# The first norm's factor and bias in the copies of the turned rows, the last norm on the vector engine, and the first tile turned early

### What is the reference?

```python
def layer_norm(x, g, b, eps=LN_EPS):
    mu = xf.mean(-1, keepdims=True)
    var = jnp.square(xf - mu).mean(-1, keepdims=True)
    return ((xf - mu) * lax.rsqrt(var + eps)).astype(x.dtype) * g + b

def run(x, states):
    x = layer_norm(x, ln0_g, ln0_b)
    mix, new_st = mixer_block(x, *st, w_in[l], ...)   # p = x @ w_in; ...; [h_a, h_b] @ w_out
    x = layer_norm(ALPHA * x + mix, ln1_g[l], ln1_b[l])
    x = layer_norm(ALPHA * x + moe(x, w_router, ...), ln2_g[l], ln2_b[l])
```

### What does the change do?

At the start the tiles are normalised without factor and bias, one tile after the other, and turned; the copies to xT multiply by the factor and add the bias as values per partition (ln_cols, turned from rows ln_rows), four of a tile's eight blocks on ScalarE (xt_low) and four on VectorE (xt_high). The factor and bias for the kept rows are loaded later and applied by VectorE (x_kept), three tiles ahead of the gate rows and two behind them. In the middle the four decay matmuls are spread among the steps Z, U and O of the sample tile; tile 0 of hg is turned before the sample's state update and copied before ScalarE's step G; mix(0) uses banks 4 and 5. At the end the last norm is two scalar_tensor_tensor instructions of VectorE, with neither ScalarE's affine step nor GpSimd's addition.

```diff
@@ -130,6 +130,7 @@
         ln_g = arena[:, arr_off(arr):arr_off(arr) + D]
         ln_b = arena[:, arr_off(arr) + D:arr_off(arr) + 2 * D]
         x = hg
+        ln_rows, ln_cols = outs[0:16, 0, :], outs[:, 1, 0:16]
 
 
         t1 = Region(KEEP, T1)
@@ -327,8 +328,8 @@
                 src = dr["x_prompt"][0, 128 * i:128 * i + 128, :] if i < PT else dr["x_sample"].rearrange("b t d -> (b t) d")
                 sp.dma_start(x[0:rows(i), i, :], src).then_inc(x_loaded[i], 16)
                 if i == 0:
-                    for ap, name in ((ln_g, "ln0_g"), (ln_b, "ln0_b")):
-                        sp.dma_start(ap, brow(dr[name], D)).then_inc(q_["ln0_loaded"], 16)
+                    for v, name in ((0, "ln0_g"), (1, "ln0_b")):
+                        sp.dma_start(ln_rows[8 * v:8 * v + 8], flat(dr[name], KD)).then_inc(x_loaded[1], 16)
             for n in range(SLOTS):
                 if n >= NW:
 
@@ -341,6 +342,8 @@
                     for i in range(TILES):
                         sp.dma_start(dr["x_kept"][128 * i:128 * i + rows(i), :], x[0:rows(i), i, :]).then_inc(q_["x_kept"], 16)
                 if n == 1:
+                    for ap, name in ((ln_g, "ln0_g"), (ln_b, "ln0_b")):
+                        sp.dma_start(ap, brow(dr[name], D)).then_inc(q_["ln0_loaded"], 16)
                     sp.dma_start(w2a2[0:64, :], dr["w2"][0]).then_inc(q_["gn_loaded"], 16)
                     sp.dma_start(w2a2[64:128, :], dr["a2"][0]).then_inc(q_["gn_loaded"], 16)
                     sp.dma_start(g2w, dr["g2"][0]).then_inc(q_["gn_loaded"], 16)
@@ -650,10 +653,6 @@
                 n = rows(i)
                 for dst, ix_ in zip(ya[i], (slotAu, slotBu)):
                     pool.indirect_dma_start(out=dst[0:n], out_offset=None, in_=dr["y_slots"], in_offset=bass.IndirectOffsetOnAxis(ap=ix_[0:n, i:i + 1], axis=0)).then_inc(ya_loaded[i], 16)
-            for i in range(TILES):
-                n = rows(i)
-                pool.wait_ge(q_["y_gained"], i + 1)
-                pool.tensor_tensor(xln[0:n, i, :], xln[0:n, i, :], l2b[0:n], ALU.add).then_inc(q_["y_ready"], 1)
 
         @block.scalar
         def _(act):
@@ -680,18 +679,24 @@
                 n = int(np.prod(src.shape)) // 128
                 act.dma_start(prow[at:at + n, :], flat(src, n)).then_inc(q_["hist_loaded"], 16)
 
-            act.wait_ge(q_["ln0_steps"], 2)
-            act.activation(rstd, mv[:, :, 1], ACT.Sqrt).then_inc(q_["x_std"], 1)
-            act.wait_ge(q_["ln0_steps"], 3)
+            def xt_low(i):
+                act.wait_ge(q_["x_turned"], i + 2)
+                act.wait_ge(q_["ln0_steps"], 2)
+                for k in range(4):
+                    v = bank[2 * (i % 2)][:, 128 * k:128 * k + rows(i)]
+                    ins = act.activation(xT[:, k, cols(i)], v, ACT.Identity, bias=ln_cols[:, 8 + k:9 + k], scale=ln_cols[:, k:k + 1])
+                ins.then_inc(q_["xt_ready"], 1)
+
             for i in range(TILES):
-                xi = x[0:rows(i), i, :]
-                act.activation(xi, xi, ACT.Identity, bias=mv[0:rows(i), i, 0:1], scale=rstd[0:rows(i), i:i + 1]).then_inc(q_["x_normed"], 1)
-            for i in range(TILES):
-                act.wait_ge(q_["x_turned"], i + 1)
-                for q in range(2):
-                    v = bank[2 * (i % 2) + q].rearrange("p (a b) -> p a b", a=4)[:, :, 0:rows(i)]
-                    ins = act.copy(xT[:, 4 * q:4 * q + 4, cols(i)], v)
-                ins.then_inc(q_["xt_ready"], 1)
+                n = rows(i)
+                xi = x[0:n, i, :]
+                act.wait_ge(q_["ln_moments"], i + 1)
+                act.activation(rstd[0:n, i:i + 1], mv[0:n, i, 1:2], ACT.Sqrt).then_inc(q_["ln_std"], 1)
+                if i:
+                    xt_low(i - 1)
+                act.wait_ge(q_["x_scaled"], i + 1)
+                act.activation(xi, xi, ACT.Identity, bias=mv[0:n, i, 0:1], scale=rstd[0:n, i:i + 1]).then_inc(q_["x_normed"], 1)
+            xt_low(PT)
 
             def to_raw(n):
                 k = raw_of(n)
@@ -874,6 +879,18 @@
                 if i:
                     act.wait_ge(q_["hb_done"], i)
                 act.copy(gate_b[0:rows(i)], bank[7][0:rows(i), :]).then_inc(q_["gate_read"], 1)
+
+            def h_copy(i):
+                n = rows(i)
+                at = (6, 6, 0)[i] if i < 3 else 4
+                act.wait_ge(q_["h_turned"], i + 1)
+                if i == 0:
+
+                    act.wait_ge(q_["o_projected"], TILES)
+                for q in range(2):
+                    v = bank[at + q].rearrange("p (a b) -> p a b", a=4)[:, :, 0:n]
+                    ins = act.copy(hT[q][:, :, cols(i)], v)
+                ins.then_inc(q_["ht_ready"], 1)
 
             for i in range(TILES):
                 act.wait_ge(q_["kt_turned"], i + 1)
@@ -920,24 +937,14 @@
             act.copy(zt, bank[6].rearrange("p (j v t) -> p j v t", j=NJ, v=2)).then_inc(q_["exps_done"], 1)
             recur(PT, "Z")
             recur(PT, "O")
+            h_copy(0)
             recur(PT, "G")
             gate_copy(PT)
 
 
 
-            def h_copy(i):
-                n = rows(i)
-                act.wait_ge(q_["h_turned"], i + 1)
-                if i == 0:
-
-                    act.wait_ge(q_["o_projected"], TILES)
-                for q in range(2):
-                    v = bank[(6 if i == 1 else 4) + q].rearrange("p (a b) -> p a b", a=4)[:, :, 0:n]
-                    ins = act.copy(hT[q][:, :, cols(i)], v)
-                ins.then_inc(q_["ht_ready"], 1)
-
             def row_std(stat, n):
-                act.wait_ge(q_["ln_moments"], stat)
+                act.wait_ge(q_["ln_moments"], TILES + stat)
                 act.activation(rstd[0:n, 0:1], mv[0:n, 0, 1:2], ACT.Sqrt).then_inc(q_["ln_std"], 1)
 
             def x1_copy(i):
@@ -948,7 +955,6 @@
                     ins = act.copy(x1T[:, 4 * q:4 * q + 4, cols(i)], v)
                 ins.then_inc(q_["x1_turned"], 1)
 
-            h_copy(0)
             h_copy(1)
             h_copy(2)
             row_std(1, rows(0))
@@ -1020,11 +1026,8 @@
                         act.activation(dhs[:, SEQ:N], bank[1][:, 0:NS], ACT.Silu).then_inc(q_["all_silu"], 1)
             for i in range(TILES):
                 n = rows(i)
-                act.wait_ge(q_["ln_moments"], TILES + i + 1)
+                act.wait_ge(q_["ln_moments"], 2 * TILES + i + 1)
                 act.activation(rstd[0:n, i:i + 1], mv[0:n, i, 1:2], ACT.Sqrt).then_inc(q_["ln_std"], 1)
-                act.wait_ge(q_["y_scales"], i + 1)
-                y = xln[0:n, i, :]
-                act.activation(y, y, ACT.Identity, bias=mv[0:n, i, 0:1], scale=rstd[0:n, i:i + 1]).then_inc(q_["y_normed"], 1)
         @block.vector
         def _(dve):
             step = [0]
@@ -1040,33 +1043,56 @@
             link(dve.memset(colg, 1.0))
             dve.memset(hg[64:128, PT, :], 0.0)
             st2 = st6
-            for i in range(TILES):
-                dve.wait_ge(x_loaded[i], 16)
+            def x_moments(i):
+                dve.wait_ge(x_loaded[i], 48 if i == 1 else 16)
                 n = rows(i)
                 for q in range(2):
                     ins = dve.bn_stats(out=st2[0:n, q, :], in_=x[0:n, i, 512 * q:512 * q + 512])
                 link(ins)
                 link(dve.bn_aggr(out=mv[0:n, i, :], in_=st2[0:n]))
-            link(dve.tensor_scalar(mv[:, :, 1], mv[:, :, 1], 1e-5, None, ALU.add))
-            dve.nop().then_inc(q_["ln0_steps"], 1)
-            dve.wait_ge(q_["x_std"], 1)
-            link(dve.reciprocal(rstd, rstd))
-
-            dve.scalar_tensor_tensor(out=mv[:, :, 0], in0=mv[:, :, 0], scalar=-1.0, in1=rstd, op0=ALU.mult, op1=ALU.mult).then_inc(q_["ln0_steps"], 1)
-            dve.wait_ge(q_["ln0_loaded"], 32)
-            for i in range(TILES):
+                dve.tensor_scalar(mv[0:n, i, 1:2], mv[0:n, i, 1:2], 1e-5, None, ALU.add).then_inc(q_["ln_moments"], 1)
+
+            def x_scales(i):
+                n = rows(i)
+                dve.wait_ge(q_["ln_std"], i + 1)
+                link(dve.reciprocal(rstd[0:n, i:i + 1], rstd[0:n, i:i + 1]))
+                dve.scalar_tensor_tensor(out=mv[0:n, i, 0:1], in0=mv[0:n, i, 0:1], scalar=-1.0, in1=rstd[0:n, i:i + 1], op0=ALU.mult, op1=ALU.mult).then_inc(q_["x_scaled"], 1)
+
+            def xt_high(i):
+                dve.wait_ge(q_["x_turned"], i + 2)
+                for k in range(4, KD):
+                    v = bank[2 * (i % 2) + 1][:, 128 * (k - 4):128 * (k - 4) + rows(i)]
+                    ins = dve.tensor_scalar(xT[:, k, cols(i)], v, ln_cols[:, k:k + 1], ln_cols[:, 8 + k:9 + k], ALU.mult, ALU.add)
+                ins.then_inc(q_["xt_high"], 1)
+
+            def x_kept(i):
                 n = rows(i)
                 xi = x[0:n, i, :]
-                dve.wait_ge(q_["x_normed"], i + 1)
+                dve.wait_ge(q_["ln0_loaded"], 32)
+                dve.wait_ge(q_["x_turned"], i + 2)
                 link(dve.tensor_tensor(xi, xi, ln_g[0:n], ALU.mult))
```

(127 more changed lines are left out.)

### What does the profiler show before the change?

How to read it: one execution, slowest core, us unless ns; L and a number is a source line. 1 busy time by engine, 2 the same in 40 slices (tenths; PEclk the granted TensorE clock), 3 DMA queues, 4 the chain that set the end, 5 groups by cost and what they waited for, 6 DMA issues and landing times.

```text
span 1062.6 us, 15960 instructions
## 1 busy us (share of the span) xinstructions
PE 901.4 (85%) x6605; PEld 590.3 (56%) x6605; DVE 425.1 (40%) x843; ACT 206.3 (19%) x470; POOL 168.7 (16%) x268
## 2 busy tenths in 40 slices
PE   1999999999989776888899899549999999999800
PEld 1678888888767545787786344524444444444300
DVE  6443445526647965455444434640000000000067
ACT  3221231322212321111102011101121112111011
POOL 8100000000348205120120000010000000000043
PEclk9899999999999676678858899669999999999955
DMA  9142222222100111100004700768999999999261
GB/s 253 33 149 60 60 60 60 60 60 61 41 19 24 43 43 31 40 1 2 1 1 164 211 40 33 297 239 333 382 397 385 389 413 394 416 394 420 89 201 69
DMA packets 74564, 169.16 MB, mean 159 GB/s; under 512 B 16684, under 2 KB 50064, under 8 KB 70160
## 3 DMA queue, kind: packets, MB, share of 16 engines
q1 hardware_dynamic: 61668, 145.64, 37.7%
q0 software_dynamic: 4496, 15.86, 4.9%
q10 hardware_dynamic: 8348, 6.93, 2.1%
HBM read 150.92 MB, written 17.50 MB: 158 GB/s over the span
## 4 chain that ended last, share of the span: by engine, by line
PE 76%; DVE 12%; issue 2%; ACT 2%; DMA 1%; POOL 1%; ACTq 0%; POOLq 0%; DVEq 0%
PE banks L1692 15%; PE banks L2114 11%; PE banks L1687 7%; PE banks L2110 6%; PE banks L2134 6%; PE banks L2039 5%; PE banks L2129 3%; DVE arena L1361 2%; PE banks L1696 1%; PE banks L2095 1%; PE banks L1884 1%; PE banks L1883 1%; PE banks L1874 1%; PE banks L2055 1%; DVE arena L1275 1%
## 5 line engine op out<-in xcount | busy, mean ns | idle before, releaser
L1692 PE MATMUL banks<-arena 128*128 128x288 f32 x704 | 175.5, 410 | 0.7 <-ACT arena L738 0.7
L1692 PEld LDWEIGHTS banks<-arena 128*128 128x128 f32 x704 | 134.0, 192 | 36.7 <-ACT arena L738 0.8
L2114 PE MATMUL banks<-arena 128*64 128x512 f32 x544 | 120.5, 596 | 0.0
L1571 DVE TENSOR_TENSOR arena<-arena,banks 128x128 f32<-128x128 f32 (+1 forms) x34 | 12.1, 355 | 269.6 <-ACT arena L985 269.6
L2114 PEld LDWEIGHTS banks<-arena 128*64 128x64 f32 x544 | 37.6, 137 | 74.9 <-issue 74.9
L1687 PE MATMUL banks<-arena 128*128 128x128 f32 (+1 forms) x640 | 74.0, 276 | 0.0
L1687 PEld LDWEIGHTS banks<-arena 128*128 128x128 f32 (+1 forms) x640 | 71.9, 181 | 1.6
L646 POOL DMA_INDIRECT arena<-x_rows,arena x17 | 15.7, 925 | 346.4 <-PE banks L2095 235.5
L2110 PE MATMUL banks<-arena 128*32 128x256 f32 x1088 | 63.9, 388 | 0.9 <-ACT arena L971 0.9
L2039 PE MATMUL banks<-arena 128*128 128x512 f32 x128 | 58.2, 615 | 5.0 <-ACT arena L936 5.0
L2134 PE MATMUL banks<-arena 128*64 128x512 f32 x272 | 62.1, 599 | 0.0
(11 more groups left out here) (497 smaller groups left out, 1392.6 us busy)
## 6 DMA issues: line engine op xcount, KB each, us to landing
arena<-we_gate SPq DMA_DIRECT2D x17, 2048.0 KB, 14.8
arena<-we_up SPq DMA_DIRECT2D x17, 2048.0 KB, 19.8
arena<-we_down SPq DMA_DIRECT2D x17, 2048.0 KB, 20.2
arena<-w_in SPq DMA_DIRECT2D x30, 512.0 KB, 4.0
y_slots<-arena ACTq DMA_DIRECT2D x34, 128.0 KB, 8.1
arena<-w_out SPq DMA_DIRECT2D x1, 4096.0 KB, 13.0
y_slots<-arena ACTq DMA_DIRECT2D x68, 32.0 KB, 10.2
arena<-x_prompt SPq DMA_DIRECT2D x4, 512.0 KB, 8.1
```

The costliest lines, as they stand in the source:

```text
L1571: dve.tensor_tensor(hid[:, part], hsl[:, part], up, ALU.mult).then_inc(q_["hid_ready"], 1)
L1692: ins = pe.matmul(out[:, c], w[:, k, :], xT[:, k, c], start=k == 0, stop=k == KD - 1)
L2114: ins = pe.matmul(A[64 * q:64 * q + 64, :].rearrange("p (g f) -> p g f", g=2), xsT[p_][:, k, 0:64], wgu[:, :, k, 256 * q:256 * q + 256], s ...
```

### What were the times without the change?

| | before |
|---|---|
| median of three runs | 1068.33 us |
| the profiled execution | 1064.28 us, its span 1062.6 us |
| TensorE (PE) busy | 901.4 us, 85% |
| VectorE (DVE) busy | 425.1 us, 40% |
| ScalarE (ACT) busy | 206.3 us, 19% |
| GpSimd (POOL) busy | 168.7 us, 16% |
| mean granted TensorE clock | 0.881 |
| chain that ended last | PE 76%, DVE 12%, ACT 2%, GpSimd 1% |

### Did it help?

The kernel now needs 1.3% less time.

The changed kernel takes 1055.9 us (median of 20 runs, 1048.08 to 1067.06), the kernel before 1067.69 us (20 runs). The medians differ by 11.8 us. The ratio is 0.9872, 95% interval 0.9848 to 0.9896: 13.7 us faster (0.0128 x 1067.69), by the interval 11 to 16 us.

A forecast was written before the change was run, and what follows sets the result against it. Chains of engines, not one engine's load, were taken to set the time at start, middle and end: +1.5 - 6.3 - 5.9 = -10.7 of 1068.3 us, a little more as before runs centre high; 1056.5 us, 8 in 10 between 1046 and 1066.

The forecast's parts named there:

- The start loses 1.5 us: Start: five tiles at 4.2 us instead of VectorE's 2.5; gate matmuls start near 36.8 instead of 35.35.
- The strict turn: Start, on ScalarE: the low copies of tile i-1 stand ahead of the normalising of tile i.
- The middle gains 6.3 us: Before the first output projection: 5.9 us for idle time and transposes, about half of 2.3 us, less 0.7 us.
- The slower clock was counted half: First output projection, 16.32 us against 14.00 for the next: about half of the 2.3 us between them counted as gained.
- a later state update: Middle: a loss of 0.7 us, taken off the gain there.
- TensorE is full behind it: Behind the first output projection: TensorE has no idle time, so the middle's 6.3 us is kept.
- The end gains 5.9 us: Last norm: a tile costs VectorE 7.05 us; five tiles end at 1053.1 instead of 1059.05.
- The fear that the serial start costs 10 us: Start, strongest way to the other side: 6 us or more a tile, 10 in all; slower by over 1% given 0.04.
- the early turn cost its gain: Middle, same adverse case: the early turn delays the state update until its gain is gone, kernel about 1070 us.

The follow-up runs named there:

- first profile: Profiled execution of the whole change, one of the three longest of its 20 runs; 1065.78 us.
- second profile: Another profiled execution of the whole change, taken for a trace of an ordinary run; 1055.06 us.

### Why was the prediction right?

The prediction was 1056.5 us, and 1055.9 was measured. Main cause of the outcome: two waits went. In the middle TensorE no longer waits 4.75 us for the first turned tile and the slower clock behind that wait is gone; with that part alone the kernel took 0.9897 of the time before, and the stretch from the sample tile's first decay matmul to the end of the first output projection 33.15 us instead of 41.61. At the end VectorE no longer stands still while GpSimd adds the bias; with the last norm alone the kernel took 0.9949, and the stretch from the first combine to the last store 34.95 us instead of 41.25.

The stretches, read from eight traces (one of each kernel that was run, two of the changed one), do not add up to the measured time to better than a few us. With 1.5 us for the start they give 1.5 - 8.8 - 6.3 = -13.6 us, next to the measured -13.7 (11 to 16 by the interval). But the start's cost is not settled, the middle gave 8.0 to 8.8 in four traces, and both traces of the whole change lost 2.2 to 2.9 us between the first projection and the first combine for a reason that is not shown; with that loss it is about -11.

That the forecast came within 1 us is partly luck. Its terms sum to -10.7 us, which is 1057.6; the further 1.1 us was added because the runs before centre above their profile, and no run shows that this makes a gain larger. The middle gave 1.7 to 2.5 us more than its term and the end 0.4 more, while the loss behind the first projection had no term at all.

- *The start loses 1.5 us because ScalarE takes the tiles in strict turn.* The strict turn held, its terms did not, and the loss is seen only at the gate matmuls. A tile was put at 4.2 us and takes 4.69: ScalarE's four copies with factor and bias take 1.51 us where 0.8 was counted, and the hand-overs 0.09 where 0.3 was. Against that the first transposes begin at 13.2 us (13.9 in the first profile), not near 16: ScalarE was done with issuing its loads at 9.9 us instead of 12.7. The change also moved two loads of 512 KB each away from there, but that they had held up the issuing was not tested apart. The two errors nearly cancel, by luck: the gate matmuls begin at 35.9 to 36.6, where 36.8 was forecast. With the old start they began at 35.4 in four traces and at 33.8 to 33.9 in two, and by the end of the projections by w_in old and new differ by 0.4 us in the mean, far within the 5.6 us between traces of the old start.
- *The middle gains 6.3 us.* Right mechanism, too small: 8.8 in the second profile, 8.0 to 8.8 over four traces. Counting from the first decay matmul, in the second profile, the sample tile's last step G begins 0.6 us sooner; between it and the projection lie 1.0 us instead of 6.85 (589.99 - 588.98, and 593.36 - 586.51), 5.8 less; the projection takes 14.00 us instead of 16.32. Two terms were mis-sized. The slower clock was counted half, and it goes whole: the granted clock over the projection was 0.86 before and is 1.00, and all five traces without the wait took 14.00 us, the three with it 16.32 to 16.70. And a later state update was put at a loss of 0.7 us; with the spread decay matmuls, which fill two waits of 0.67 and 0.79 us, G is between 0.6 sooner and 0.1 later. With the early turn but the decays in one block, G was 1.9 us later and the gain 6.2, near the forecast.
- *TensorE is full behind it, so the gain is kept.* Held as far as the projections go: with the middle alone, from the first projection's end to the fourth's beginning 32.96 us, as before the change. Further on the whole change lost the 2.2 to 2.9 us said above; with the middle and the last norm but the old start the stretch was 408.7 us, within the 408.2 to 408.8 of the kernels without that loss.
- *The end gains 5.9 us.* Held: 6.3. A tile was put at 7.05 us and takes 6.98. That GpSimd's add was what held VectorE was shown by moving only that add to VectorE: an instruction of 1.22 us more in each tile, and yet a period of 6.93 us instead of 7.83, and 4.8 of the 6.3 us.
- *The fear that the serial start costs 10 us* did not come true: it would have needed 6 us a tile, and a tile takes 4.69. Nor did the early turn cost its gain: its own 1.5 us put the state update 1.6 us later, and 6.2 us were gained all the same.

The Trainium skill, page "SBUF — State Buffer", section "Who interferes with whom", states that "A DVE instruction with two SBUF inputs contends with a GpSimd instruction that reads SBUF". The traces agree: before the change the small VectorE instruction, with two inputs in SBUF, began 0.03 us behind GpSimd's add and took 2.33 us against its 2.34.

### What carries over to other kernels?

Read the durations of the smallest instructions: one that works on one element for each partition and takes 2.3 us is a wait in disguise, and the engine to move is the one that runs beside it. Ahead of a long dense stretch of TensorE, bring the first operand's turn and copy forward past the last dependent steps; it saves the wait and the slower clock behind it. When per-tile work is handed round a ring of engines, compare the ring's full round (here 4.69 us) with the busiest engine's share before (here 2.5), not the work that was removed. And a forecast that comes true as a sum may hide terms that err against each other: check the terms one by one.

### What did the runs show of the hardware?

- After a pause of TensorE, equal work takes unequal time in different executions. The same 64 matmuls of 128 x 288 behind a pause took between 15.79 and 18.66 us over the eight traces: 15.79 where the granted clock was 1.00 over them, 17.29 at 0.91, 18.20 at 0.87. Where it was 1.00 (2.4 GHz) throughout, as later in each projection stage, they took 15.74. The Trainium skill, page "TensorE: Matmul & The Clock Gate", section "What's actually happening", says of the slow beginning that it is "run-variable"; these traces agree.
- A projection of 32 matmuls of 128 x 512 took 14.00 us where TensorE had been busy up to it (granted clock 1.00) and 16.32 us behind a wait of 4.75 us (0.86).
- A VectorE instruction on one element for each partition took 2.33 us beside GpSimd's add of 128 x 1024 (2.34 us) and 0.16 us without it.
- In the stretch between the gate matmuls and the decays the traces differ by up to 12 us, nearly the size of the change's whole gain; that the clock makes all of this is not shown. Windows of the first and then of the second trace of the changed kernel, which begin with the stretch (its length, then busy time and count of PE, PEld, DVE, ACT and POOL, granted clock, DMA share, GB/s):

```profile
420.00:480.00 60.00, 50.97 (x423) 44.35 (x423) 26.00 (x53) 10.08 (x21) 7.87 (x6) 0.63 0.08 19
```

```profile
420.00:480.00 60.00, 51.90 (x460) 46.14 (x461) 32.71 (x63) 9.69 (x20) 12.20 (x8) 0.70 0.08 19
```

The same kernel was granted 0.63 in one and 0.70 in the other, and the first trace is at the decays 10.2 us later (581.42 and 571.18). A difference of less than 1% in this kernel has to be read from stretches, not from totals.
